# Second-half key projection and head norm moved behind the first gathers; three modulation tiles of layer two computed on TensorE in the front

### What is the reference?

```python
for layer in range(DEPTH):
    mod = c_act @ ada_w[layer] + ada_b[layer]
    sh1, sc1, g1, sh2, sc2, g2 = [m[:, None, :] for m in jnp.split(mod, 6, axis=-1)]
    h = rms_norm(x, norm_mix_g[layer]) * (1.0 + sc1) + sh1
    if layer % 2 == 0:
        q, k, v, u = jnp.split(h @ ab_w_in[e], [D_ATTN, 2 * D_ATTN, 3 * D_ATTN], axis=-1)
        q = rms_norm(q.reshape(b, s, N_HEADS_A, HEAD_DIM), ab_q_gain[e])
        k = rms_norm(k.reshape(b, s, N_HEADS_A, HEAD_DIM), ab_k_gain[e])
        y_attn = dilated_sliding_attention(q, k, v)
        y_pool = multiscale_pool(u, pool_w[e], pool_scale[e])
        y = jnp.concatenate([y_attn, y_pool], axis=-1) @ ab_w_out[e]
    else:
        y = short_gated_conv(h, conv_w_in[o], conv_w[o], conv_w_out[o])
    x = x + g1 * y
    h = rms_norm(x, norm_ffn_g[layer]) * (1.0 + sc2) + sh2
    x = x + g2 * peer_ffn(h, ...)

# peer_ffn, per chunk of 128 tokens: 8 heads, top 16 of product keys
    act = jax.nn.gelu(jnp.einsum('td,thkd->thk', xc, u_tab[expert]), approximate=False)
    return jnp.einsum('thk,thkd->td', (g * act).astype(xc.dtype), v_tab[expert])
```

### Which lines change?

The query, key and pool projections of the second half stood in the front; the key projection, the head norm and its two transposes now open the lane of the second half's attention, behind the first gathers. Query and key of the second half move out of ring buffer 2 into an area that the attention uses later, so the third gather waits for the first half's transposes alone. Tile (0, 7) goes from VectorE to TensorE. Tiles (1, 0), (1, 1) and (1, 6) of layer two, each two loads and eight matmuls, are computed in the front and leave the lane in the gathers of layer one.

```diff
--- before.py
+++ after.py
@@ -50,16 +50,18 @@
 CONV_PAIRS = KC // 2
 
 
-VECTOR_TILES = [(0, i) for i in (4, 5, 6, 7, 8, 9)]
+VECTOR_TILES = [(0, i) for i in (4, 5, 6, 8, 9)]
 POOL_TILES = [(1, 2), (1, 3), (0, 10), (0, 11)]
 PIECES = 4
+
+GAP_TILES = [(1, 0), (1, 1), (1, 6)]
 
 SHARED = 4
 ROW_PARTS = (2, 5)
 COLUMN_PARTS = {0: 0, 1: 1, 3: 2, 4: 3}
 
 COST = {"modpart": 2.2, "dmod": 3.0, "outp": 3.5, "mod": 1.2, "norm": 5.0, "normT": 1.5, "in": 7.0, "out": 7.0, "outread": 1.4, "hrep": 2.0,
-        "query": 3.6, "key": 0.6, "score": 3.0, "probT": 1.0, "value": 1.0, "attout": 1.0, "attT": 1.0, "conv": 10.5,
+        "query": 3.6, "qknorm": 4.0, "qkT": 1.2, "pool": 1.6, "poolout": 1.2, "key": 0.6, "score": 3.0, "probT": 1.0, "value": 1.0, "attout": 1.0, "attT": 1.0, "conv": 10.5,
         "convread": 2.8, "route": 2.3, "pick": 3.0, "relay": 1.0, "wg": 0.1, "finish": 3.0}
 
 
@@ -70,7 +72,7 @@
 
     def mods(layer, parts):
 
-        tiles = [2 * part + half for part in parts for half in range(2)]
+        tiles = [2 * part + half for part in parts for half in range(2) if (layer, 2 * part + half) not in GAP_TILES + POOL_TILES]
         steps = [("modpart", layer, tiles[0])]
         for this, after in zip(tiles, tiles[1:]):
             steps += [("modpart", layer, after), ("mod", layer, this)]
@@ -151,7 +153,8 @@
             lane(projection(vb) + normed(vb, 1), g0 + 13, g0 + 18)
             lane(mods(layer, (5,)), g0 + 30, g0 + 46)
         else:
-            lane(attention(1) + projection(1) + normed(1, 1), g0 + 1, g0 + 17)
+            late = [("in", 1, 1), ("qknorm", 1), ("qkT", 1, 0), ("qkT", 1, 1)]
+            lane(late + attention(1) + projection(1) + normed(1, 1), g0 + 2, g0 + 18)
         lane(replicas(vb), g0 + 50, g0 + 60)
         end = g0 + 66
         lane([("finish", va)], end, end + 1)
@@ -172,14 +175,16 @@
     order += normed(0, 0)[1:]
     order += [("in", 0, 0), ("norm", 1, 0), next(d), ("in", 1, 0), next(d)] + normed(1, 0)[1:]
     order += [("qknorm", 0), ("mod", 0, 4), ("in", 2, 0), next(d), ("qkT", 0, 0), ("qkT", 0, 1), next(d), ("in", 3, 0)]
-    order += [("score", 0, 0), ("mod", 0, 5), ("pool", 0), ("score", 0, 1), next(d), ("in", 0, 1), ("probT", 0, 0), next(d)]
-    order += [("poolout", 0), ("value", 0, 0), ("mod", 0, 6), ("in", 1, 1), next(d), ("probT", 0, 1), next(d)]
-    order += [("value", 0, 1), ("outp", 0, 0), ("mod", 0, 7), ("attout", 0), ("in", 3, 1), next(d), next(d), ("attT", 0)]
-    order += [("mod", 0, 8), next(d), ("outp", 0, 1), next(d), ("mod", 0, 9), ("out", 0, 0), ("qknorm", 1), ("out", 0, 1)]
-    order += [("qkT", 1, 0), ("qkT", 1, 1), ("pool", 1), ("poolout", 1)]
-    order += [("outread", 0, 0), ("outread", 0, 1), ("norm", 0, 1)] + [("mod", *tile) for tile in POOL_TILES[:2]] + normed(0, 1)[1:]
+    order += [("score", 0, 0), ("mod", 0, 5), ("pool", 0), ("score", 0, 1), next(d), ("modpart", 0, 7), ("probT", 0, 0), next(d)]
+    order += [("poolout", 0), ("value", 0, 0), ("outp", 0, 0), ("mod", 0, 6), ("probT", 0, 1), ("mod", 0, 7), next(d)]
+    order += [("value", 0, 1), ("in", 0, 1), ("attout", 0), next(d), ("attT", 0)]
+    order += [("outp", 0, 1), ("mod", 0, 8), next(d), ("in", 3, 1), next(d), ("mod", 0, 9), ("out", 0, 0), ("out", 0, 1)]
+    order += [("outread", 0, 0), ("outread", 0, 1)] + [("modpart", *GAP_TILES[0]), ("pool", 1), ("poolout", 1), ("mod", *GAP_TILES[0])]
+    order += [("norm", 0, 1), ("modpart", *GAP_TILES[1])] + [("mod", *tile) for tile in POOL_TILES[:2]] + normed(0, 1)[1:]
+    order += [("mod", *GAP_TILES[1])]
     first = routing(0, [0])
-    order += queries(0, [0]) + first[:-1] + [("in", 2, 1)] + queries(0, [1]) + first[-1:]
+    order += queries(0, [0]) + [("modpart", *GAP_TILES[2])] + first[:-1] + [("in", 2, 1), ("mod", *GAP_TILES[2])]
+    order += queries(0, [1]) + first[-1:]
     order += replicas(0) + [("mod", *tile) for tile in POOL_TILES[2:]]
     lane([("wg", 0, 0)] + routing(0, [1]), 0, 3)
     for n in range(VISITS * GG):
@@ -204,9 +209,9 @@
         name, *w = stage
         c = w[0] % CHUNKS
         if name == "modpart":
-            return [(S0 if w[1] // 2 == 5 else T0 if w[0] else 2, stage)]
+            return [(S0 if w[1] // 2 == 5 else 2 if not w[0] or tuple(w) in GAP_TILES else T0, stage)]
         if name == "mod":
-            if tuple(w) in POOL_TILES:
+            if tuple(w) in POOL_TILES + GAP_TILES:
                 return [(3, stage)]
             return [(S1 if w[1] // 2 == 5 else T1 if w[0] else 3, stage)]
         if name == "normT":
@@ -336,8 +341,9 @@
         carry = flat_at(5900, 2 * KC, "p (k t) -> p k t", k=KC)
 
 
-        qk = ring[:, 2, :].rearrange("p (c n) -> p c n", c=CHUNKS)
-        sq = ring[:, 3, 0:1024]
+
+        qk = (ring[:, 2, 0:1024], keep[:, 6144:7168])
+        sq = (ring[:, 3, 0:1024], keep[:, 7168:8192])
         utok = ring[:, 3, 1024:2048].rearrange("p (c n) -> p c n", c=CHUNKS)
         dT = ring[:, 5, 0:1024].rearrange("p (c g t) -> p c g t", c=CHUNKS, g=GROUPS)
         poolm = ring[:, 6, 0:1536].rearrange("p (w g t) -> p w g t", w=3, g=GROUPS)
@@ -350,7 +356,7 @@
         def sums_of(layer, i):
 
             if (layer, i) not in POOL_TILES:
-                return modsum[:, i % 2, :]
+                return modsum[:, summed_tiles.index(("mod", layer, i)) % 2, :]
             return {(1, 2): ring[:, 5, 2 * NT:3 * NT], (1, 3): ring[:, 5, 3 * NT:4 * NT],
                     (0, 10): grow[:, 1, 0:NT], (0, 11): grow[:, 1, NT:D]}[layer, i]
 
@@ -561,7 +567,7 @@
                 if n < 2:
                     wait_full(pool, "in", 3, 1)
                 elif n == 2:
-                    wait_full(pool, "qkT", 1, 1)
+                    wait_full(pool, "qkT", 0, 1)
                 elif n == 4:
                     pool.wait_ge(pool_added, len(POOL_TILES))
                 elif n == 5:
@@ -732,7 +738,7 @@
                 bank = open_bank("qkT", c, i)
                 for j in range(4):
                     last = nc.tensor.transpose(bank[:, j * P:(j + 1) * P],
-                                               qk[:, c, i * NT + j * P:i * NT + (j + 1) * P], ident[:, :])
+                                               qk[c][:, i * NT + j * P:i * NT + (j + 1) * P], ident[:, :])
                 last.then_inc(full_of("qkT", c, i), 1)
 
             def pool_(c):
@@ -950,7 +956,7 @@
                 before = summed_tiles.index(("mod", layer, i)) - 2
                 if before >= 0:
                     wait_full(act, *summed_tiles[before])
-                nc.scalar.activation(modsum[:, i % 2, :], bank_of("modpart", layer, i)[:, :], ACT.Copy)\
+                nc.scalar.activation(sums_of(layer, i), bank_of("modpart", layer, i)[:, :], ACT.Copy)\
                     .then_inc(free_of("modpart", layer, i), 1)
 
             def mod_(layer, i):
@@ -986,7 +992,7 @@
 
             def in_(i, c):
                 wait_full(act, "in", i, c)
-                dst = (qk[:, c, 0:NT], qk[:, c, NT:2 * NT], vtok[:, c, :], utok[:, c, :])[i]
+                dst = (qk[c][:, 0:NT], qk[c][:, NT:2 * NT], vtok[:, c, :], utok[:, c, :])[i]
                 nc.scalar.activation(dst, bank_of("in", i, c)[:, :], ACT.Copy).then_inc(free_of("in", i, c), 1)
 
             def qkT(c, i):
@@ -1162,10 +1168,10 @@
                     k = 4 * half + q
                     scale = silu32[:, k, 31:32]
                     if k == 0:
-                        last = nc.vector.tensor_scalar(modsum[:, i % 2, :], w[:, q, :], scale, None, ALU.mult)
+                        last = nc.vector.tensor_scalar(sums_of(layer, i), w[:, q, :], scale, None, ALU.mult)
                     else:
-                        last = nc.vector.scalar_tensor_tensor(out=modsum[:, i % 2, :], in0=w[:, q, :], scalar=scale,
-                                                              in1=modsum[:, i % 2, :], op0=ALU.mult, op1=ALU.add)
+                        last = nc.vector.scalar_tensor_tensor(out=sums_of(layer, i), in0=w[:, q, :], scalar=scale,
+                                                              in1=sums_of(layer, i), op0=ALU.mult, op1=ALU.add)
                     if q < 3:
                         link(last)
                 last.then_inc(mod_added, 1)
@@ -1205,9 +1211,9 @@
             def qknorm(c):
                 wait_read(dve, "in", 0, c)
                 wait_read(dve, "in", 1, c)
-                h16 = qk[:, c, :].rearrange("p (h d) -> p h d", d=HD)
-                link(nc.vector.tensor_tensor(sq, qk[:, c, :], qk[:, c, :], ALU.mult))
-                link(nc.vector.tensor_reduce(ssq, sq.rearrange("p (h d) -> p h d", d=HD), axis=AX.X, op=ALU.add))
+                h16 = qk[c].rearrange("p (h d) -> p h d", d=HD)
+                link(nc.vector.tensor_tensor(sq[c], qk[c], qk[c], ALU.mult))
+                link(nc.vector.tensor_reduce(ssq, sq[c].rearrange("p (h d) -> p h d", d=HD), axis=AX.X, op=ALU.add))
                 link(nc.vector.tensor_scalar(veq, ssq, 1.0 / HD, EPS, ALU.mult, ALU.add))
                 rsqrt(rsq, veq, r2q)
```

### Where does the old version spend its time?

How to read it: one execution, slowest core, us unless ns; L and a number is a source line. 1 busy time by engine, 2 the same in 40 slices (tenths; PEclk the granted TensorE clock), 3 DMA queues, 4 the chain that set the end, 5 groups by cost and what they waited for, 6 DMA issues and landing times.

```text
span 1672.5 us, 19523 instructions
## 1 busy us (share of the span) xinstructions
PE 1174.3 (70%) x6632; PEld 482.0 (29%) x6632; DVE 1077.1 (64%) x2444; ACT 473.6 (28%) x1495; POOL 719.4 (43%) x624
## 2 busy tenths in 40 slices
PE   6978876767776686676766698776687766555665
PEld 2446422223222242332213166222223211101100
DVE  2675567764555686766586764766566777777754
ACT  1312542322232232222233221232233322322221
POOL 0897434543343343344444422344344545444441
PEclk8998787787777687778867799887788777777765
DMA  9974989999999999999999999999999999999995
GB/s 382 355 272 165 393 332 421 417 421 421 421 421 420 421 420 421 421 421 421 421 420 418 420 421 420 409 397 421 421 421 421 420 422 420 420 421 421 421 418 233
DMA packets 94007, 667.85 MB, mean 399 GB/s; under 512 B 10556, under 2 KB 11068, under 8 KB 14036
## 3 DMA queue, kind: packets, MB, share of 16 engines
q0 software_dynamic: 76032, 545.29, 78.9%
q1 hardware_dynamic: 17876, 121.32, 18.1%
HBM read 665.52 MB, written 1.05 MB: 399 GB/s over the span
## 4 chain that ended last, share of the span: by engine, by line
DMA 37%; PE 32%; DVE 18%; issue 6%; ACT 5%; POOL 1%; ACTq 0%; DVEq 0%; SPq 0%; POOLq 0%
DMA t_ring<-in_uv,t_ids 34%; PE p_t L860 6%; DVE t_ring L1347 6%; PE p_a L915 5%; PE p_b L915 5%; PE p_a L842 3%; PE p_b L842 2%; PE p_a L726 2%; DMA t_wring<-in_ada 2%; ACT L1099 1%; ACT t_wt L1105 1%; DMA t_wring<-in_w_conv 1%; POOL t_ring L579 1%; DVE t_modsum L1167 1%; PE p_t L898 1%
## 5 line engine op out<-in xcount | busy, mean ns | idle before, releaser
L579 POOL DMA_INDIRECT t_ring<-in_uv,t_ids x512 | 577.4, 1128 | 873.2 <-PE p_a L915 449.0
L1347 DVE CUSTOM_DVE_ANT_0 t_ring<-t_ring,t_hrep 128x1024 f32<-128x1024 f32 x512 | 629.6, 1247 | 417.7 <-DMA t_ring<-in_uv,t_ids 250.8
L915 PE MATMUL p_b<-t_ring,t_wt 128*32 128x512 f32 x1024 | 344.0, 842 | 239.7 <-ACT t_wt L1105 238.2
L915 PE MATMUL p_a<-t_ring,t_wt 128*32 128x512 f32 x1024 | 324.4, 783 | 209.3 <-ACT t_wt L1105 207.9
L1099 ACT ACTIVATE t_gel<-t_dots 128x1 f32<-128x1 f32 x512 | 102.8, 201 | 631.6 <-DVE t_dots L1347 628.8
L1105 ACT ACTIVATE t_wt<-t_wg,t_gel 128x32 f32<-128x32 f32 x512 | 164.5, 321 | 105.8 <-PE p_a L915 33.4
L915 PEld LDWEIGHTS p_b<-t_ring,t_wt 128*32 128x32 f32 x1024 | 42.5, 125 | 481.4 <-ACT t_wt L1105 477.9
L915 PEld LDWEIGHTS p_a<-t_ring,t_wt 128*32 128x32 f32 x1024 | 41.9, 121 | 400.3 <-ACT t_wt L1105 387.2
L860 PE MATMUL p_t<-t_hT,t_wring 128*128 128x128 f32 (+1 forms) x768 | 124.6, 323 | 4.0 <-ACT t_hT L982 2.3
L860 PEld LDWEIGHTS p_t<-t_hT,t_wring 128*128 128x128 f32 x768 | 112.1, 201 | 33.1 <-issue 23.4
L1099 ACT ACT_TABLE_LOAD x35 | 44.9, 1283 | 52.8 <-DVE t_dots L1347 52.5
(11 more groups left out here) (180 smaller groups left out, 1128.4 us busy)
## 6 DMA issues: line engine op xcount, KB each, us to landing
t_wring<-in_ada SPq DMA_DIRECT2D x40, 1024.0 KB, 10.4
t_wring<-in_w_q SPq DMA_DIRECT2D x24, 1024.0 KB, 10.3
t_wring<-in_w_conv SPq DMA_DIRECT2D x24, 1024.0 KB, 11.3
t_wring<-in_w_out SPq DMA_DIRECT2D x16, 1024.0 KB, 9.0
t_ring<-in_ada POOLq DMA_DIRECT2D x16, 512.0 KB, 6.3
t_ring<-in_uv,t_ids POOLq DMA_INDIRECT x512, 18.1
t_hrep<-in_w_in SPq DMA_DIRECT2D x4, 1024.0 KB, 11.6
t_ring<-in_w_in SPq DMA_DIRECT2D x4, 1024.0 KB, 26.3
```

Of the source, the lines that this page charges most:

```text
L579: nc.gpsimd.indirect_dma_start(out=ring[:, u % RING, :], out_offset=None, in_=a[f"uv{v // CHUNKS}"], in_offset=bass.IndirectOffsetOnAxis(a ...
L915: last = nc.tensor.matmul(bank[BLK * b:BLK * b + BLK, :], wt[:, n % 2, s, :], ring[:, u % RING, D + half * NT:D + (half + 1) * NT], start= ...
L1347: last = nc.vector.tensor_tensor_reduce(out=ring[:, u % RING, 0:D], in0=ring[:, u % RING, 0:D], in1=hrep[:, v % CHUNKS, u % QUAD, :], scal ...
```

### How fast was the old version?

| | before |
|---|---|
| median of 3 runs | 1680.12 us (1672.97 to 1681.55) |
| profiled execution, its span | 1674.54 us, 1672.5 us |
| busy PE, DVE, ACT, POOL | 1174.3 (70%), 1077.1 (64%), 473.6 (28%), 719.4 us (43%) |
| moved by transfers | 667.85 MB, mean 399 GB/s |
| chain that ended last | DMA 37%, PE 32%, DVE 18%, issue 6%, ACT 5% |

### Did it help?

The kernel now needs 0.65% more time.

| | before | after |
|---|---|---|
| median | 1675.36 us (1672.34 to 1682.05, 10 runs) | 1687.02 us (1678.42 to 1693.40, 10 runs) |
| ratio, with its 95% interval | | 1.0065 (1.0047 to 1.0083), 11 us slower |
| profiled execution, its span | 1674.54 us, 1672.5 us | 1679.87 us, 1676.3 us |
| moved by transfers | 667.85 MB | 667.85 MB |

The profiled execution of the changed kernel is near the lower end of its ten, so its trace shows less of the loss than the median. The forecast was counted from 1680.12 us, a median of three; ten executions of the kernel before give 1675.36 us.

What follows compares the result with a forecast made beforehand. Transfers were taken to set the pace once gathers run: start of the gathers, plus bytes left at 421 GB/s, plus stalls. 15 + 6 - 8 = 13 us off 1680 gave 1667 us, range 1654 to 1680.

Steps and rivals of the forecast that it cites:

- bytes moved forward: Three layer-two tiles, six loads of 1.05 MB, leave the full-rate stretch of the gathers: 6.3 MB at 421 GB/s, 15 us off.
- a shorter front: Before the first gather: head norm, tile (0, 7) and a key projection leave their engines, gap tiles are added; net 6 us off.
- lost in the early gathers: Projection, head norm and transposes fall where TensorE is busy 16.7 of 21 us; 8 us more lost.
- nine buffers hide part: In the early gathers, nine buffers were to hide part of the late work, leaving 8 us more lost.
- The way to the other side: Front wins nothing and grows 5.6 us, early gathers lose 20 us: 1691 us; slower by over 0.5% got 0.08.

### Why was the prediction wrong?

The forecast was 1667 us, 13 us under a median of 1680, from three terms: 15 us for bytes moved forward, 6 us for a shorter front, 8 us lost in the early gathers. It came to 1687.0 against 1675.4 us, 11 us slower. The first term held, the other two fell.

**Main cause: the late work behind the gathers costs its full length there, and moving it costs 16 us net.** The key projection, head norm and transposes of the second half, put behind the first gathers, make the kernel 15.6 us slower by the ratio of 1.0093 (1695.7 against 1677.8 us) when only the query projection's place in the front changes with them. Put back into the front of the changed kernel, they take its ratio to the kernel before from 1.0065 to 0.9970, 16 us. Both are net of what the front gained. In the traces the changed kernel loses 21.0 us from gather 0 to gather 57. With the attention at the same places but the late work in the front it loses 3.6 us, so 17.4 us are the late work's. Its length in the trace after is 8.1 us on TensorE, 6.5 on VectorE and 2.0 on TensorE, 16.6 in sum. The prediction allowed 8 us for all of it, on the ground that nine buffers hide part; this is the term that it had wrong most, 21.0 us in its place. The buffers hid nothing that the runs show: each gather needs VectorE, then ScalarE, then TensorE, and a buffer is free only behind TensorE's sum. With TensorE on the projection and a query no gather was issued for 11.2 us and VectorE idled 8.2; then the norm held VectorE and TensorE idled 5.5.

The prediction also looked at the wrong stretch. It priced the late work by the window from 230 to 251 us, where the transfers moved 321 GB/s before and TensorE was busy 16.7 of 21 us. The work ran from 194.6 to 220.6 us, where they had moved 422 GB/s (182 to 210 us) and 341 GB/s (210 to 230 us). The Trainium skill says of these queues, on the page "PSUM — Partial Sum Buffer", section "Engine vs sequencer instructions", that those of ScalarE, VectorE and GpSimd are strictly first in, first out and that matmuls start and complete in program order; the idle times of 8.2 and 5.5 us agree.

Support from a third side: with six of eight matmuls and most of the norm left out, and every stage at its place, the time fell from 1687.0 to 1678.6 us. That was 10.6 us of work, and the loss from gather 0 to 57 fell by 10.4 us. With the work moved still nearer to the first gather, and the attention spread wider, it rose to 1698.8 us.

**What was not the cause.** The attention of the second half is shifted from gathers 2 to 14 into gathers 10 to 20. With these places alone, and the late work in the front, the kernel took 1675.5 us, against 1672.5 with the old places: 3 us by the medians, and the intervals of the two ratios overlap. The half clock is not the main cause either: the kernel with the places alone ran from 223 to 265 us at a granted clock of 0.50, which is 1.2 GHz, and was still not slower than the kernel before. What the half clock costs by itself no run separates from the places. Of the clock the Trainium skill says, on the page "TensorE: Matmul & The Clock Gate", section "Part 1: The HAM clock gate (the "warmup" mystery)", that it is halved or full by how busy the engine has been. The trace of the changed kernel agrees: TensorE was busy 3.7 of 7 us from 223 to 230 us at a granted clock of 0.81, and from 230 to 237 us the clock was 0.50:

```profile
223.00:230.00 7.00, 3.71 (x13) 1.00 (x12) 6.45 (x17) 5.20 (x10) 0.94 (x1) 0.81 0.91 356
230.00:237.00 7.00, 3.90 (x12) 1.38 (x11) 5.60 (x15) 4.13 (x13) 3.30 (x2) 0.50 0.46 157
```

**The front did not get shorter.** The prediction took 11 us off for the head norm (8.4 us), a modulation tile and a projection and put 5.6 us on for the gap tiles, 6 us net. This step failed too. The front of the changed kernel issued its first gather at 168.1 us in one execution; two experiments with the same front issued it at 179.3 and 175.3 us, and before the change it was 169.7. With the gap tiles and the late work both in the front it was 177.0 and 185.4 us. So in the mean of these few executions the late work's leaving took 7 us off the front (from 181 to 174), and the gap tiles and the modulation tile moved to TensorE had put some 11 us on, where 5.6 us were allowed for the gap tiles. This is an estimate, and one execution speaks against it: with the late work moved and no gap tile in the kernel the first gather still came at 175.7 us. The medians agree that the front got longer rather than shorter: 11 us of loss plus 16 us that came back from the moved loads leave 27, of which the early gathers took 21, so some 5 to 6 us for the front, an estimate that mixes medians and single traces. Two things speak for a front that is not shorter. VectorE was relieved (66.7 us busy from 40 to 166 us, before 84.5), but TensorE was not (108.6 against 110.0 us of 126): the modulation tiles filled what the projection left. And the chain had two waits for weights, 7.2 and 7.0 us, where it had one of 7.2 before. That every modulation tile takes two of the three weight buffers is the likely reason, which no run isolates. Reordering the stages around these two waits changed nothing (1687.9 us), so the waits are where the time shows, not shown to be what sets it. What bounds the front stays open.

The windows that this rests on, before and then after:

```profile
40.00:80.00 40.00, 40.00 (x119) 19.09 (x118) 26.89 (x39) 12.97 (x40) 32.73 (x24) 0.98 0.93 372
80.00:130.00 50.00, 39.78 (x129) 21.10 (x128) 36.58 (x42) 4.51 (x12) 46.28 (x32) 0.90 0.80 274
130.00:166.00 36.00, 30.25 (x146) 22.00 (x145) 21.05 (x65) 9.54 (x27) 25.30 (x20) 0.86 0.40 145
```

```profile
40.00:80.00 40.00, 38.29 (x128) 17.83 (x127) 27.05 (x38) 13.67 (x41) 34.11 (x25) 0.96 0.95 387
80.00:130.00 50.00, 39.84 (x146) 20.47 (x144) 25.87 (x32) 4.02 (x9) 45.41 (x34) 0.93 0.88 311
130.00:166.00 36.00, 30.50 (x193) 22.48 (x190) 13.75 (x53) 9.53 (x23) 21.95 (x17) 0.91 0.66 253
```

**The bytes moved forward gave what was forecast.** Six loads of 1.05 MB at 421 GB/s are 15 us. From gather 57 to gather 140, where these loads used to pass, the changed kernel's lag falls from 19.3 to 2.6 us, and with the late work in the front from +9.6 to -6.5 us, 16 to 17 us in both. In the kernel without gap tiles the lag stays, 25.3 and 23.9 us. So the gap tiles are the good half of this change: with them, with the modulation tile moved to TensorE and without the late move the kernel took 1672.5 us, 0.3% less than before.

**The way to the other side** was named: a front that wins nothing and grows by 5.6 us, and late work paid in full, 20 us, which gave 1691 us, 11 us above the 1680 that it was counted from. The change measured 11 us above its base, and in the traces the early gathers lost 21.0 us. That way held, and it was given 0.08.

### What carries over to other kernels?

In a loop whose every step passes several engines one after the other, work put between the steps can cost its own length, summed over the engines that it passes. Here 16.6 us of it cost 17 us, with nine buffers in the ring and with transfers that had run at 422 GB/s where it started. Price such work by this sum first, and take something off only for a wait that the trace shows it will fill. Find the stretch by the order of the gathers, since a window some 30 us later has other limits. Moving work off one engine's chain helps only if the next engine has room as well: here VectorE lost 17.8 us of work in the front, TensorE 1.4, and the front did not get shorter. Bytes taken out of a stretch that runs at full rate were worth their length: 15 us were forecast, and 16 to 17 came.

### What did the runs show of the hardware that was not expected?

- The front's length differs by far more than a stage between kernels whose front has the same order, one execution each: first gather at 168.1, 179.3 and 175.3 us, and at 177.0 and 185.4 us for another order. A single trace cannot price a change of 6 us in the front.
- In the kernel with the attention's new places and the late work in the front, TensorE's granted clock was 0.50 in the mean over 42 us (223 to 265 us) while its rows were busy 33.8 of 42 us, and the transfers still moved 354 GB/s on average.
